# A router in four column groups with its own end of the out projection, early weights for the closing gate, and the first expert's context products ahead of its latents

## The chip, the core and the metric

The kernel runs on one core of one Trainium2 chip. TensorE (PE) multiplies, VectorE (DVE) and ScalarE (ACT) work on its results, GpSimd (POOL) issues the indirect transfers and takes powers, SyncE (SP) issues the other transfers. The metric is the device time of one execution in microseconds, the median over executions.

## What is computed

One layer of a hybrid diffusion backbone in fp32, over 256 context and 1024 latent tokens of 1024 channels. Both sub-layers, cut to what the change touches:

```python
mix = (g_a * o_a + g_b * o_g) @ w_out
x = x + gt_m * rms_norm(mix, g_post_mix)

h = rms_norm(x, g_pre_ffn) * (1.0 + sc_f) + sh_f
x = x + gt_f * rms_norm(ec_ffn(h, w_router, w1, w3, w2), g_post_ffn)

def ec_ffn(h, w_router, w1, w3, w2):
    aff = jax.nn.softmax((xt @ w_router).astype(jnp.float32), axis=-1)
    top_v, top_i = lax.top_k(aff.T, cap)
    xs = jnp.take(xt, top_i, axis=0)
    hid = jax.nn.silu(jnp.einsum('ecd,edf->ecf', xs, w1)) * jnp.einsum('ecd,edf->ecf', xs, w3)
    ye = jnp.einsum('ecf,efd->ecd', hid, w2) * top_v[..., None].astype(h.dtype)
    out = jnp.zeros((n, D), h.dtype).at[top_i.reshape(-1)].add(ye.reshape(-1, D))
```

There are 16 experts; each takes 32 context and 128 latent tokens. gt_f, the closing gate, is one sixth of the modulation, silu(c) times w_mod plus a bias.

## The kernel before

The program is a row of stages, written out by hand for each engine; a stage of an engine begins when the other engines have ended the one before (`begin`, `end`). Within a stage each engine runs its instructions in the order of its function, and semaphores are the only link. Three stages matter here.

**The out projection** (`pe_out`, `act_out`, `dve_out`, `sp_out`) runs over NT = 10 tiles of 128 tokens, the first two of them context. For a tile t, TensorE turns the mixed rows (`mix_turn`, L2183), ScalarE and VectorE split them into a high and a low part (`tile_high`, L2261; `tile_low`, L2349), and TensorE multiplies them with w_out in two halves of 512 columns (`project`, L2196, 24 matmuls each: three products of split parts for each of 8 blocks of channels). ScalarE squares the result (`square_mix`), VectorE scales it and adds the input row (`residual`, L2358 to L2369), ScalarE squares that (`square_x1`), and VectorE normalises it (`normal`, L2374 and L2379), with the inverse root taken on GpSimd. TensorE turns the normalised rows (`turn`, L2210), ScalarE and VectorE keep four blocks each with gain and shift (`keep_h2`, L2283 and L2388), and TensorE routes them: `route` (L2222) is 8 fp32 matmuls, 16 instructions, whose stationary operand is a block of 128 tokens and whose moving operand is a window of 128 columns of the router's weights, of which 16 count. `soft` on VectorE and ScalarE makes a softmax of them over the experts (L2394 to L2400, exponential L2289), `turn_aff` (L2230) turns the 16 affinities of each token and `keep_aff` (L2296) keeps them. The steps of several tiles are interleaved: in iteration t TensorE projects tile t, routes t - 2, turns the affinities of t - 3, turns the mixed rows of t + 1 and the normalised ones of t - 1. Three iterations behind the last projection finish the rest. At the end of iterations 5 to 8 VectorE also takes eight of the best context tokens of each expert (`best_eight`).

**Top-k** (`dve_topk`, `pe_topk`, `act_topk`, `sp_topk`). VectorE takes the best 128 latents in 16 rounds of eight (`best_eight`: L2453, L2454, L2456). TensorE turns the context choices, then computes the closing gate's two rows of modulation (L2518, L2519) from weights that SP loads at the start of the stage, turns the first four experts' gathered context rows (`turn_ctx_slots`, L2693), runs `contexts(0, 0)` (L2712), spreads the gate rows over the partitions (L2528), once VectorE has multiplied them with a gain after its round 12 (L2481), and turns the latents' values and indices (L2531, L2532). ScalarE and VectorE then join the two halves of the latents, and GpSimd gathers the first expert's rows.

**The experts** (`pe_moe`, `act_moe`, `dve_moe`, `sp_moe`). For expert e and product i (0 and 1: the halves of w1 and w3; 2: w2) `latents` (L2761) multiplies the 128 latent rows, both operands split, and `contexts` (L2712) the 32 context rows, as 32 matmuls with 32 stationary columns that go to four groups of PSUM partitions by turns. Each pair of weight halves lands in a fixed place (`pair_raw[i]`, `load_pair`), ScalarE and VectorE split it in chunks through a ring of six (L2822, L2917). `contexts(e, 0)` and `(e, 1)` stand between the latents' products of their expert, except that those of expert 0 stand ahead of them all. Between `contexts(e, 1)` and `(e, 2)` ScalarE keeps the result (`keep_ctx`, L2834), TensorE turns it (`turn_ctx`, L2743), and ScalarE and VectorE make the hidden rows (`silu_ctx`, L2841; `hidden_ctx`, L2930).

In the iteration the order on TensorE is

```python
project(t, 0); route(t - 2); turn_aff(t - 3); mix_turn(t + 1); project(t, 1); turn(t - 1)
```

## Time and profile before

| | |
|---|---|
| median of 3 executions | 2634.69 us (2630.0 to 2635.04) |
| the profiled execution | 2633.41 us |
| its span, first to last instruction | 2631.6 us |
| TensorE busy | 2487.8 us (95%) |
| VectorE busy | 1801.2 us (68%) |
| ScalarE busy | 1374.5 us (52%) |
| mean granted TensorE clock | 0.972 of full speed |

A timeline row gives the start in microseconds from the span's start, the duration (for several merged instructions from the first start to the last end), the engine, the line of the source, the operation with what it writes and reads, its shape and the count; in brackets the idle time before it and who ended it. A row of a table by stretches gives the window, its length, the busy time and in brackets the instructions of TensorE, its weight loads, VectorE, ScalarE and GpSimd, then the granted clock, the busy share of the DMA engines and GB/s.

### The profile page before, as it was taken

The page shows a single profiled execution, that of the slowest core. Times are in us where ns is not written, and L with a number is a line of the kernel's source. Part 1 is how long each engine was busy: PE and PEld are TensorE (multiplying, and loading weights), DVE is VectorE, ACT ScalarE, POOL GpSimd, SP SyncE. Part 2 cuts the span into 40 slices and gives each one's busy share as a digit, 9 for nine tenths or more (in the row PEclk, how much of TensorE's full clock was granted, in tenths as well). Part 3 has the DMA queues.
Part 4 walks back from the last instruction along what each step waited for, and adds up shares of the span by engine and source line. Part 5 has one row for each costly group of instructions (what it writes and reads, how often), then busy time and mean ns, then how long its engine had stood idle before and what let it go on. Part 6 is the DMA issues. An engine that isn't in the chain of part 4 may idle for free.

```text
span 2631.6 us, 38194 instructions
## 1 busy us (share of the span) xinstructions
PE 2487.8 (95%) x14959; PEld 1893.9 (72%) x14959; DVE 1801.2 (68%) x2841; ACT 1374.5 (52%) x2391; POOL 306.7 (12%) x313
## 2 busy tenths in 40 slices
PE   7999799999999999999999999996999999999994
PEld 3574499999788587676767887873677777777773
DVE  2654678888578635757677878557767777677775
ACT  2543467777445424444345553432766666666663
POOL 1441101110000001010101001000101101110011
PEclk8999899999999999999999999997999999999997
DMA  9320000000433301001013336527688988889886
GB/s 319 124 94 33 0 1 1 1 1 1 97 96 81 103 17 36 21 25 32 3 39 85 88 73 161 189 100 280 206 314 287 309 311 279 310 286 315 289 283 210
DMA packets 180996, 361.85 MB, mean 138 GB/s; under 512 B 9626, under 2 KB 41964, under 8 KB 178770
## 3 DMA queue, kind: packets, MB, share of 16 engines
q1 hardware_dynamic: 167036, 308.84, 33.2%
q0 software_dynamic: 13216, 50.34, 8.4%
q8 instruction: 119, 1.95, 0.3%
q14 instruction: 59, 0.48, 0.1%
q10 hardware_dynamic: 566, 0.24, 0.0%
HBM read 304.35 MB, written 38.27 MB: 130 GB/s over the span
## 4 chain that ended last, share of the span: by engine, by line
PE 62%; issue 22%; DMA 8%; DVE 5%; ACT 2%; POOL 1%; SPq 0%; POOLq 0%; DVEq 0%; ACTq 0%
PE ps L1210 15%; PE ps L1658 7%; PE ps L851 7%; DMA ffn_scratch<-WK 7%; PE ps L823 5%; PE ps L1618 5%; PE ps L228 5%; PE ps L2196 4%; PE ps L1721 2%; PE ps L1704 1%; PE ps L1632 1%; PE ps L2761 1%; DMA R<-in_w_mod_dram 1%; PE ps L1681 1%; PE ps L1602 1%
## 5 line engine op out<-in xcount | busy, mean ns | idle before, releaser
L2822 ACT ACTIVATE RWr<-R 128x1024 fp32r<-128x1024 f32 x384 | 377.9, 1054 | 73.7 <-PE ps L2761 69.8
L2917 DVE TENSOR_TENSOR W_low<-R,RWr 128x1024 fp32r<-128x1024 f32 x256 | 301.4, 1220 | 77.3 <-ACT RWr L2822 75.2
L2761 PE MATMUL ps<-RWr,R1r 128*128 128x512 f32 x1024 | 329.6, 396 | 6.0 <-DVE R1r L2905 4.3
L2761 PEld LDWEIGHTS ps<-RWr,R1r 128*128 128x128 f32 x1024 | 193.0, 188 | 58.4 <-issue 14.2
L1210 PE MATMUL ps<-W_high,tile_high 128*128 128x512 f32 x560 | 220.5, 394 | 9.2 <-DVE W_low L1315 6.4
L1210 PE MATMUL ps<-W_low,tile_high 128*128 128x512 f32 x560 | 219.6, 392 | 0.0
L1210 PE MATMUL ps<-W_high,tile_low 128*128 128x512 f32 x560 | 219.5, 392 | 0.0
L1658 PE MATMUL ps<-R3r 128*128 128x512 f32 (+1 forms) x640 | 188.4, 371 | 2.9 <-issue 2.9
L2917 DVE TENSOR_TENSOR tile_high<-R,RWr 128x1024 fp32r<-128x1024 f32 x128 | 150.9, 1220 | 29.9 <-ACT RWr L2822 29.6
L2761 PE MATMUL ps<-RWr,R3r 128*128 128x512 f32 x512 | 167.8, 399 | 0.0
L1244 ACT ACTIVATE tile_high<-R 128x512 fp32r<-128x512 f32 x140 | 87.5, 627 | 136.6 <-PE ps L1210 132.0
L823 PE MATMUL ps<-W_high,R3r 128*128 128x256 f32 x768 | 152.2, 294 | 0.0
L2761 PE MATMUL ps<-W_low,R1r 128*128 128x512 f32 x384 | 150.4, 392 | 0.0
L228 PE MATMUL ps<-RW,R 128*128 128x512 f32 x320 | 142.5, 599 | 0.0
L1618 PE MATMUL ps<-R,RW 128*128 128x512 f32 (+1 forms) x384 | 140.5, 521 | 0.0
L1658 PEld LDWEIGHTS ps<-R3r 128*128 128x128 f32 x640 | 116.5, 190 | 23.8 <-issue 3.8
L1210 PEld LDWEIGHTS ps<-W_high,tile_high 128*128 128x128 f32 x560 | 106.2, 190 | 34.8 <-issue 12.8
L1833 ACT ACTIVATE R3r<-R 128x512 fp32r<-128x512 f32 x80 | 50.0, 629 | 154.1 <-PE ps L1658 154.1
L2712 PE MATMUL ps<-R 128*32 128x256 f32 x2048 | 121.4, 390 | 5.6 <-ACTq L2548 4.2
L823 PEld LDWEIGHTS ps<-W_high,R3r 128*128 128x128 f32 x768 | 124.3, 195 | 0.9
L1210 PEld LDWEIGHTS ps<-W_high,tile_low 128*128 128x128 f32 x560 | 106.1, 189 | 22.3
L1210 PEld LDWEIGHTS ps<-W_low,tile_high 128*128 128x128 f32 x560 | 106.0, 189 | 21.8
(380 smaller groups left out, 5266.0 us busy)
## 6 DMA issues: line engine op xcount, KB each, us to landing
R<-in_w_dram SPq DMA_DIRECT2D x96, 2048.0 KB, 13.3
RW<-RW POOLq DMA_DIRECT2D x16, 1024.0 KB, 7.0
RW<-in_w_in_dram SPq DMA_DIRECT2D x11, 1024.0 KB, 5.9
R<-in_w_mod_dram SPq DMA_DIRECT2D x5, 2048.0 KB, 13.5
RW<-in_w_in_dram SPq DMA_DIRECT2D x5, 2048.0 KB, 9.0
RW<-in_w_mod_dram SPq DMA_DIRECT2D x4, 2048.0 KB, 11.8
WK<-in_w_mod_dram SPq DMA_DIRECT2D x3, 2048.0 KB, 7.9
mix_scratch<-R SPq DMA_DIRECT2D x10, 512.0 KB, 3.0
```

The costliest lines, as they stand in the source:

```text
L228: m = pe.matmul(out, lhs(k), Wslot[slot][:, k, off:off + width], start=(k == 0), stop=(k == KD - 1))
L823: m = pe.matmul(ps[:, b * 2 * P:(b + 1) * 2 * P], kT[a][:, g, b * P:(b + 1) * P], qst[g][c_][:, hp * 2 * P:(hp + 1) * 2 * P], start=(n == ...
L851: m = pe.matmul(ps[:, 7 * BANK + j * VW:7 * BANK + (j + 1) * VW], probs[u % 3][:, b, j * P:(j + 1) * P], vv[:, b, g * VW:(g + 1) * VW], st ...
L1210: i = pe.matmul(bank(q % BANKS), row_parts[a][:, m % 4, k, :], Wsplit[b][:, HALF_K * (C % 2) + k, :], start=(c not in (1, 5) and k == 0 an ...
L1244: act.activation(row_parts[0][:, m % 4, :, :], src, ACT.Copy).then_inc(S("tile_high"), 1)
L1618: m = pe.matmul(bank((2 if n == 1 else 0) + a, w), Wslot[gla_u % 2][:, k, a * DK:(a + 1) * DK], hT[:, k, c0:c0 + w], start=(k == 0), stop= ...
L1658: m = pe.matmul(bank(2 + n % 2, joint_width(h)), half[a][s][:, k % 4, :], w[b][:, k, 0:joint_width(h)], start=(k == 0 and z == 0), stop=(k ...
L2196: m = pe.matmul(bank(b), x[i][:, k, :], w[j][:, k, :], start=(k == 0 and n == 0), stop=(k == KD - 1 and n == 2))
L2712: m = pe.matmul(ps[c_ * CAP_CTX:(c_ + 1) * CAP_CTX, 4 * BANK + cols:4 * BANK + cols + CQ], x, pair_raw[i][c_ // 2][:, k, (c_ % 2) * CQ:(c_ ...
L2761: m = pe.matmul(bank(bank_of(e, i, j)), stat[a][:, k, :], w[b][:, k % 2, :], start=(k == 0 and z == 0), stop=(k == KD - 1 and z == 2))
L2822: act.activation(ring_high[n % RING], pair_raw[i][j][:, 2 * q:2 * q + 2, :], ACT.Copy).then_inc(S("weights_high"), 1)
L2917: dve.tensor_tensor(ring_low[n % RING], pair_raw[i][j][:, 2 * q:2 * q + 2, :], ring_high[n % RING].bitcast(F32), ALU.subtract).then_inc(S( ...
```

## The change

- The router's matmul has its operands exchanged: the stationary one is now a block of router weights, 32 columns of which 16 count, the moving one 128 tokens. Block k goes to column group k mod 4, so the sums stand in four groups of 32 partitions of one bank. ScalarE copies them (`keep_logit_sums`), and one fp32 matmul with `sel_e`, a folded identity, adds the groups and turns them at once (`logits`). Softmax and the turn of the affinities follow as before, a tile later on ScalarE and VectorE.
- The last two tiles get banks of their own (`logits_at`, `aff_at`), and what follows the last projection is written out instead of three more iterations. VectorE's `keep_h2` of tile 8 moves behind the residual of tile 9.
- The closing gate's weights are loaded on SP in iterations 3 and 6 of the out projection, to places of `pair_raw`. Its product on VectorE follows round 9 instead of round 12, TensorE spreads all four rows into four banks, ahead of `contexts`.
- `contexts(0, 0)` and `(0, 1)` and the turn of their result stand in top-k, ahead of the turn of the chosen values; `contexts(0, 2)` stands ahead of the latents of expert 0. SP loads the pairs of expert 0 by halves, behind the modulation rows whose weights lie in the same places. The third pair of expert 1 waits for the splits of the third pair of expert 0.

```diff
-        wr = sb("wr", [P, KD * NE + P - NE])
+        wr = sb("wr", [P, KD, GROUP])
+        sel_e = sb("sel_e", [P, NE])
...
+        EARLY_BY = {g2_u: 2, g2_u + 1: 3}
...
+            ch(dve.tensor_reduce(sel_e[:, :], ident[:, :].rearrange("p (c m) -> p m c", c=4)[:, 0:NE, :], AX, ALU.add))
...
+        def logits_at(t):
+            return (t - LAST_TWO) * BANK if t >= LAST_TWO else 7 * BANK + P
+
+        def aff_at(t):
+            return (t - LAST_TWO + 2) * BANK if t >= LAST_TWO else 7 * BANK
...
+                if t == 3:
+                    load_closing(sp, 0)
+                if t == 6:
+                    sp.wait_ge(S("mix_turned"), 4)
+                    load_closing(sp, 1)
...
                 pe.wait_ge(S("h2_kept_act"), t + 1)
                 pe.wait_ge(S("h2_kept_dve"), t + 1)
                 if t >= 1:
-                    pe.wait_ge(S("aff_made"), t)
+                    pe.wait_ge(S("logit_sums_kept"), t)
                 else:
                     pe.wait_ge(S("rows_kept"), 4)
                 for k in range(KD):
 
-                    m = pe.matmul(bank(6, P), h2T[t % 2][:, k, :], wr[:, k * NE:k * NE + P], start=(k == 0), stop=(k == KD - 1))
+                    c_ = k % 4
+                    m = pe.matmul(ps[c_ * GROUP:(c_ + 1) * GROUP, 6 * BANK:6 * BANK + P], wr[:, k, :], h2T[t % 2][:, k, :], start=(k < 4), stop=(k >= 4))
...
+            def logits(t):
+                pe.wait_ge(S("logit_sums_kept"), t + 1)
+                if t >= LAST_TWO:
+                    pe.wait_ge(S("out_banks_free"), NT)
+                elif t >= 1:
+                    pe.wait_ge(S("router_exp"), t)
+                pe.matmul(ps[:, logits_at(t):logits_at(t) + NE], logit_sums[t % 2], sel_e[:, :], start=True, stop=True).then_inc(S("logits_turned"), 1)
...
-            for t in range(NT + 3):
-                if t < NT:
-                    project(t, 0)
+            for t in range(NT):
+                project(t, 0)
                 if t < 2:
...
-                if 0 <= t - 2 < NT:
+                if t >= 2:
                     route(t - 2)
-                if 0 <= t - 3 < NT:
-                    turn_aff(t - 3)
                 if t + 1 < NT:
                     mix_turn(t + 1)
-                if t < NT:
-                    project(t, 1)
+                project(t, 1)
                 if t == 0:
                     pe_bcast(pe, 2, 6)
-                if 0 <= t - 1 < NT:
+                if t >= 3:
+                    turn_aff(t - 3)
+                if t >= 2:
+                    logits(t - 2)
+                if t >= 1:
                     turn(t - 1)
+
+            route(NT - 2)
+            turn(NT - 1)
+            turn_aff(NT - 3)
+            logits(NT - 2)
+            route(NT - 1)
+            logits(NT - 1)
+            turn_aff(NT - 2)
+            turn_aff(NT - 1)
...
+            def keep_logit_sums(t):
+                act.wait_ge(S("routed"), t + 1)
+                if t >= 2:
+                    act.wait_ge(S("logits_turned"), t - 1)
+                act.activation(logit_sums[t % 2], bank(6, P), ACT.Copy).then_inc(S("logit_sums_kept"), 1)
...
+                if t >= 4:
+                    keep_aff(t - 4)
+                if t >= 3:
+                    soft(t - 3)
                 if t + 1 < NT:
                     tile_high(t + 1)
-                if t < NT:
-                    square_mix(t)
-                if 0 <= t - 1 < NT:
+                if t >= 2:
+                    keep_logit_sums(t - 2)
+                square_mix(t)
+                if t == NT - 1:
+                    keep_aff(t - 3)
+                if t >= 1:
                     keep_h2(t - 1)
-                if t < NT:
-                    square_x1(t)
+                square_x1(t)
+
...
+            keep_logit_sums(NT - 2)
+            soft(NT - 3)
+            keep_h2(NT - 1)
+            keep_aff(NT - 3)
+            soft(NT - 2)
+            keep_logit_sums(NT - 1)
+            keep_aff(NT - 2)
+            soft(NT - 1)
+            keep_aff(NT - 1)
...
+            for t in range(NT):
                 if t == 1:
                     keep_row(3)
-                if 0 <= t - 2 < NT:
-                    soft(t - 2)
+                if t >= 3:
+                    soft(t - 3)
...
-                if 0 <= t - 1 < NT:
+                if 1 <= t < NT - 1:
                     keep_h2(t - 1)
-                if t < NT:
-                    residual(t)
-                    normal(t)
+                residual(t)
+                if t == NT - 1:
+                    keep_h2(t - 1)
+                normal(t)
...
+            soft(NT - 3)
+            keep_h2(NT - 1)
+            soft(NT - 2)
+            soft(NT - 1)
...
+        ROW_BANK, SPREAD_BANK = (2, 5), (0, 3, 5, 2)
...
-                if r == 12:
+                if r == 9:
...
-                s_ = (g2_u + n) % 2
-                pe.wait_ge(w_full[s_], w_ready[g2_u + n])
-                if n == 0:
-                    pe.wait_ge(S("chosen"), 2)
+                pe.wait_ge(w_full[slot[g2_u + n]], w_ready[g2_u + n])
                 for k in range(KD):
-                    pe.matmul(bank(5 * n, BLK, 2), cS[:, k, :], Wslot[s_][:, k, :], start=(k == 0), stop=False)
...
             turn_ctx_slots(pe, 0)
-            contexts(pe, 0, 0)
-            pe.wait_ge(S("gates_moved"), 2)
-            pe.wait_ge(S("slots_kept_act"), 1)
+            pe.wait_ge(S("gates_moved"), 3)
+            pe.wait_ge(S("chosen"), 2)
             for n in range(4):
                 j, h = n // 2, n % 2
-                if n >= 2:
-                    pe.wait_ge(S("rows_kept"), 4 + n - 1)
-                pe.matmul(bank(6 - n % 2), pick[:, j, :], grow[:, h * BLK:(h + 1) * BLK], start=True, stop=True).then_inc(S("rows_spread"), 1)
+                pe.matmul(bank(SPREAD_BANK[n]), pick[:, j, :], grow[:, h * BLK:(h + 1) * BLK], start=True, stop=True).then_inc(S("rows_spread"), 1)
+            contexts(pe, 0, 0)
+            contexts(pe, 0, 1)
+            pe.wait_ge(S("rows_kept"), 4 + 4)
+            turn_ctx(pe, 0)
...
+                act.activation(G2b[j][:, h * BLK:(h + 1) * BLK], bank(SPREAD_BANK[n]), ACT.Copy).then_inc(S("rows_kept"), 1)
+            keep_ctx(act, 0)
+            silu_ctx(act, 0)
...
+            load_half(sp, 0, 0, 0)
+            load_half(sp, 0, 1, 0)
+            sp.wait_ge(S("mod_row"), NU + 1)
+            load_half(sp, 0, 0, 1)
+            load_half(sp, 0, 1, 1)
+            sp.wait_ge(S("mod_row"), NU + 2)
+            load_pair(sp, 0, 2)
...
+        closing = (pair_raw[0][1], pair_raw[2][0])
+
+        def load_closing(sp, n):
+            [(src, c0, width, _)] = units[g2_u + n]
+            sp.dma_start(closing[n], src[:, c0:c0 + width].rearrange("(k p) n -> p k n", p=P)).then_inc(w_full[slot[g2_u + n]], 16)
+
+        def load_half(sp, e, i, j):
+            src, half = ((w1[0][e], i), (w3[0][e], i))[j] if i < 2 else (w2[0][e], j)
+            sp.dma_start(pair_raw[i][j], src[:, half * BLK:(half + 1) * BLK].rearrange("(k p) n -> p k n", p=P)) \
+                .then_inc(S(f"pair_landed{i}"), 16)
...
-                    if e == 1 and i < 2:
+                    if e == 1:
...
+            return 3 * e + h + 1 if e else (2, 3, 1)[h]
...
-            contexts(pe, 0, 1)
+            contexts(pe, 0, 2)
             turn_slots(0)
...
-                turn_ctx(e)
+                if e:
+                    turn_ctx(pe, e)
...
-                contexts(pe, e, 2)
+                if e:
+                    contexts(pe, e, 2)
...
+            hidden_ctx(0)
```

TensorE, iteration 8 of the out projection, between its two projections and behind the second. In the names, WK holds the turned normalised rows, wr the router weights, R and RW other buffers. Before:

```order
L2222 MATMUL ps<-wr,WK 128x128 [waits aff_made,h2_kept_dve,h2_kept_act]
L2222 MATMUL ps<-wr,WK 128x128 x7
L2230 MATMUL ps<-ident,R 16x128 [waits aff_kept,aff_made]
L2183 MATMUL ps<-ident,R 128x128 [waits h2_kept_dve,h2_kept_act]
L2183 MATMUL ps<-ident,R 128x128 x7
```

Now:

```order
L2241 MATMUL ps<-WK,wr 32x128 [waits logit_sums_kept,h2_kept_dve,h2_kept_act]
L2241 MATMUL ps<-WK,wr 32x128 x7
L2201 MATMUL ps<-ident,R 128x128 [waits h2_kept_dve,h2_kept_act]
L2201 MATMUL ps<-ident,R 128x128 x7
...
L2259 MATMUL ps<-ident,R 16x128 [waits aff_kept,aff_made]
L2250 MATMUL ps<-sel_e,R 128x16 [waits router_exp,logit_sums_kept]
L2228 MATMUL ps<-ident,WK 128x128 [waits mixT_dve,xhat_made]
L2228 MATMUL ps<-ident,WK 128x128 x7
```

The route has changed its operands, the affinity turn has moved behind the second projection, and the logits matmul is new there.

VectorE, last tile of the out projection. Before:

```order
L2388 TENSOR_SCALAR WK<-ps,A,modT 128x128 [waits dve_chain,routed,x_turned]
L2388 TENSOR_SCALAR WK<-ps,A,modT 128x128 [waits dve_chain] x3
L2358 TENSOR_TENSOR st<-st 128x1 [waits dve_chain,mix_squared]
L2359 TENSOR_SCALAR st<-st 128x1 [waits dve_chain]
L2365 SCALAR_TENSOR_TENSOR WK<-ps,st,WK 128x512 [waits dve_chain,x1_stored1,out_rstds]
```

Now:

```order
L2416 TENSOR_TENSOR st<-st 128x1 [waits dve_chain,mix_squared]
L2417 TENSOR_SCALAR st<-st 128x1 [waits dve_chain]
L2423 SCALAR_TENSOR_TENSOR WK<-ps,st,WK 128x512 [waits dve_chain,x1_stored1,out_rstds]
L2423 SCALAR_TENSOR_TENSOR WK<-ps,st,WK 128x512 [waits dve_chain]
L2427 TENSOR_TENSOR WK<-WK 128x1024 [waits dve_chain,rows_landed4]
L2446 TENSOR_SCALAR WK<-ps,A,modT 128x128 [waits routed,x_turned,x1_made]
L2446 TENSOR_SCALAR WK<-ps,A,modT 128x128 [waits dve_chain] x3
L2432 TENSOR_SCALAR st<-st 128x1 [waits dve_chain,x_sumsq]
```

`keep_h2` of tile 8 (L2388, now L2446) stands between the residual and the normalisation.

TensorE, top-k stage, behind the modulation rows. Before:

```order
L2693 MATMUL ps<-ident,WK 128x128 [waits ctx_rows_gathered]
L2693 MATMUL ps<-ident,WK 128x128 x7
L2712 MATMUL ps<-R 32x256 [waits rows_scaled,pair_landed0,slots_kept_dve,slots_kept_act]
L2712 MATMUL ps<-R 32x256 x31
L2528 MATMUL ps<-R,WK 128x512 [waits slots_kept_act,gates_moved]
L2528 MATMUL ps<-R,WK 128x512
L2528 MATMUL ps<-R,WK 128x512 [waits rows_kept] x2
L2531 MATMUL ps<-ident,R 128x16 [waits chosen]
...
L2712 MATMUL ps<-R 32x256 [waits chosen,stage_done_pool,pair_landed1,stage_done_dve,stage_done_act]
L2712 MATMUL ps<-R 32x256 x31
L2726 MATMUL ps<-ident,WK 128x128 [waits rows_kept,rows_gathered0]
```

Now:

```order
L2590 MATMUL ps<-R,WK 128x512 [waits chosen,gates_moved]
L2590 MATMUL ps<-R,WK 128x512 x3
L2793 MATMUL ps<-R 32x256 [waits rows_scaled,pair_landed0,slots_kept_dve,slots_kept_act]
L2793 MATMUL ps<-R 32x256 x31
L2793 MATMUL ps<-R 32x256 [waits pair_landed1]
L2793 MATMUL ps<-R 32x256 x31
L2802 MATMUL ps<-ident,carry 128x128 [waits ctx_kept,rows_kept]
L2802 MATMUL ps<-ident,carry 128x128 x3
L2597 MATMUL ps<-ident,R 128x16 [waits chosen]
...
L2793 MATMUL ps<-R,WK 32x256 [waits chosen,hidden_made,stage_done_pool,pair_landed2,stage_done_dve,stage_done_act]
L2793 MATMUL ps<-R,WK 32x256 x31
L2817 MATMUL ps<-ident,WK 128x128 [waits rows_gathered0]
```

The spread (L2528, now L2590) stands ahead of `contexts` (L2712, now L2793), of which two are now ahead of the turn of the chosen values (L2531, now L2597), and the third is the one ahead of the first latents' turn.

## Rows read from the trace of the kernel before

**Rows 1.** table by stretches: out projection, top-k twice, experts

```profile
1640.00:1722.00 82.00, 82.00 (x455) 69.78 (x454) 42.10 (x86) 32.98 (x73) 6.61 (x12) 1.00 0.43 161
...
1793.00:1803.00 10.00, 1.02 (x25) 0.90 (x26) 8.67 (x26) 1.19 (x4) 1.09 (x1) 0.50 0.76 263
1803.00:1821.00 18.00, 18.00 (x42) 3.44 (x41) 17.17 (x41) 0.00 (x0) 0.00 (x0) 0.91 1.05 389
...
1900.00:1950.00 50.00, 50.00 (x374) 37.81 (x373) 36.28 (x37) 33.86 (x42) 7.92 (x5) 1.00 0.90 305
```

**Rows 2.** timeline of TensorE, out projection, iteration 8: start, duration, row

```profile
1749.30 1.95 PE L2222 MATMUL ps<-wr,WK 128*128 128x128 f32 x16
1751.18 0.39 PE L2230 MATMUL ps<-ident,R 128*16 128x128 f32 x2
1751.50 1.09 PE L2183 MATMUL ps<-ident,R 128*128 128x128 f32 x8
```

**Rows 3.** timeline of TensorE: matmuls with 32 stationary columns, and two before them

```profile
153.99 1.92 PE L356 MATMUL ps<-WK 128*32 128x512 f32 x16
...
1890.65 0.39 PE L2761 MATMUL ps<-tile_high,R3r 128*128 128x512 f32 x1
1890.87 0.39 PE L2761 MATMUL ps<-RWr,R3r 128*128 128x512 f32 x1
1891.19 3.66 PE L2712 MATMUL ps<-R,WK 128*32 128x256 f32 x64
```

**Rows 4.** timeline of VectorE, out projection: normalisation of two tiles in turn

```profile
1737.06 0.75 DVE L2379 TENSOR_SCALAR WK<-WK,st 128x1024 f32<-128x1024 f32 x1 [0.72 <-POOL st L2328]
...
1752.06 0.75 DVE L2379 TENSOR_SCALAR WK<-WK,st 128x1024 f32<-128x1024 f32 x1 [0.72 <-POOL st L2328]
```

**Rows 5.** timelines of ScalarE, VectorE and TensorE, tail of the out projection

```profile
1774.11 0.19 ACT L2269 ACTIVATION_READ_ACCUMULATOR WK<-ps 128x1 f32 x1
...
1776.10 0.16 DVE L2358 TENSOR_TENSOR st<-st 128x1 f32<-128x1 f32 x1
...
1781.37 0.15 DVE L2374 TENSOR_SCALAR st<-st 128x1 f32<-128x1 f32 x1 [1.29 <-ACT WK L2274]
...
1787.14 3.79 PE L2222 MATMUL ps<-wr,WK 128*128 128x128 f32 x16 [2.12 <-ACTq L2285]
```

**Rows 6.** timeline of VectorE, top-k stage: first instruction, one round, products, last

```profile
1793.40 0.17 DVE L2464 CAST R<-R 16x32 f32<-16x32 uint32 x1 [1.21 <-ACTq L223]
...
1822.45 0.69 DVE L2453 MAX8 R<-R 48x8 f32<-48x512 f32 x1
...
1824.74 1.50 DVE L2481 TENSOR_TENSOR R<-ps,WK 2x512 f32<-2x512 f32 x2
...
1832.98 0.22 DVE L2486 TENSOR_SCALAR R<-R 16x128 f32<-16x128 f32 x1
```

**Rows 7.** timeline of TensorE, top-k stage

```profile
1802.84 8.73 PE L2518 MATMUL ps<-RW,cS 128*2 128x512 f32 x16 [8.21 <-DMA RW<-in_w_mod_dram]
...
1812.45 7.03 PE L2518 MATMUL ps<-RW,cS 128*2 128x512 f32 x16
...
1825.67 5.88 PE L2712 MATMUL ps<-R 128*32 128x256 f32 x64 [4.22 <-ACTq L2548]
...
1836.55 0.87 PE L2532 MATMUL ps<-ident,R 16*128 16x16 f32 x4
...
1839.71 5.68 PE L2712 MATMUL ps<-R 128*32 128x256 f32 x64 [1.37 <-DVEq L223]
```

**Rows 8.** timeline of ScalarE: the table load ahead of the first exponential

```profile
1663.69 1.28 ACT L2289 ACT_TABLE_LOAD   x1 [2.22 <-DVE st L2397]
1664.99 0.28 ACT L2289 ACTIVATE R<-ps,st 128x16 f32<-128x16 f32 x1
```

**Rows 9.** timelines of TensorE and VectorE, end of expert 0

```profile
1884.30 0.60 PE L2743 MATMUL ps<-ident,carry 128*128 128x128 f32 x4
...
1890.27 4.63 DVE L2917 TENSOR_TENSOR W_low<-R,RWr 128x1024 fp32r<-128x1024 f32 x4 [0.30 <-ACT RWr L2822]
```

109 lines of the change are left out of this document (55 added, 54 removed).

## The prediction

> **What bounds the kernel now.** I read the busy time and granted clock by stretch first, then the order of TensorE's instructions in one iteration of the out projection, then the same iteration on VectorE, then every engine through the top-k stage. From 1640 to 1722 us TensorE is busy 82.00 of 82 us, and again 50.00 of 50 from 1900 on [rows 1]: there whatever TensorE does not have to do comes off the end. Between lie two stretches where it idles and others set the time: the tail of the out projection and the top-k stage. In top-k VectorE's sixteen rounds run without a break to 1833.2 [rows 6]; the reader should see that TensorE then turns the chosen values only at 1836.55, because it is still spreading the gate rows [rows 7]. T stands below for the start of that stage, 1793.40 [rows 6].
>
> **The out loop.** An iteration has 48 projection matmuls, two sets of eight transposes, a route and an affinity turn. The route takes 1.88 us (1749.30 to 1751.18), the turn 0.32 [rows 2]. The new route has the same 16 instructions, but with 32 stationary columns in four column groups. No such piece of 128 moving columns exists in this trace. At 512 columns 16 instructions took 1.92 us, at 256 columns 64 took 3.66, so 0.120 and 0.057 us each [rows 3]. The price halves with the columns, so I take 0.03, or 0.50 us a route. The bounds are 0.43 (a quarter of 1.7) and 0.91 (no gain below 256 columns). The added logits matmul loads 128 columns and moves 16; the nearest row is the affinity turn, 0.32, and I take 0.30, bounds 0.15 and 0.45. An iteration thus gets 1.88 - 0.50 - 0.30 = 1.08 us shorter where TensorE sets it. The 16 instructions come in changed tiling twice an iteration. At 1891.19 the first grouped instruction starts 0.32 us after the last full one (1890.87), where two full ones stand 0.22 apart [rows 3]: 0.1 us, inside the 0.50. The Trainium skill, TensorEngine Tiling (Array Packing), Key Properties, says that changing the tiling mode drains the engine. By that a switch would cost a matmul's 0.39 less its 0.22 spacing, 0.17 instead of 0.10 us, and two in each of 8 iterations some 1 us in all: 2617.9. The row's step of 0.32 speaks for the smaller.
>
> VectorE is the second limit. From one latent tile's normalisation to the next (1737.06 to 1752.06) it takes 15.00 us [rows 4], just what TensorE takes, and in iterations 6 to 8 it also has a round of the context top-k. All its waits there are for partners inside its own loop, one of them ScalarE's copy of the affinities, 0.3 us by the exponential of the same size [rows 8], which the new order puts ahead of the exponential. So iterations 6 to 8 win 0.3 us each, not 1.08. Iterations 2 to 5 have no such round and win 4 x 1.08 = 4.3; iteration 9 has no next tile to wait for and wins 1.88 + 0.32 - 0.50 = 1.7 until its last projection, as turn and logits stand behind it. Together **7.0 us**, from 4.5 (0.68 an iteration, nothing in 6 to 8) to 9.
>
> **The tail.** ScalarE's squares of the last tile end at 1774.30, but VectorE starts the residual at 1776.10, behind keep_h2 of tile 8 [rows 5]. In the new order the residual is first: minus 1.8. keep_h2 (1.75) then lies in the 1.29 us wait for ScalarE, and sticks out 0.5. The last route is busy for 3.79 us at the lower clock, twice an iteration's 1.95 [rows 2, 5]; the new one should take twice 0.50. The new steps behind it are ScalarE's copy, some 0.36 with its wait, and a logits matmul at the lower clock, 0.55, twice the 0.30 less its end. That gives -1.8 + 0.5 - 2.7 + 0.9 = **-3.1 us** (bounds -2.0 and -3.6). Out projection in all: -10.1.
>
> **The top-k stage.** The modulation matmuls no longer wait 8.21 us for weights [rows 7]; they start when four 4 KB loads land, by my estimate at T + 3.5 (SP issues them in the first 1.2 us, and 4 us more would not matter). They take 8.73 + 0.95 + 7.0 + 1.0 = 17.7, the context transposes 1.0: done at T + 22. That alone wins nothing, since VectorE's rounds set the stage. Its two products now come after 10 rounds instead of 13. A round takes 2.29 us (1822.45 to 1824.74); 1824.74 is T + 31.3, and 3 rounds less is T + 24.5, with the products done at T + 26.0 [rows 6]. From there TensorE spreads four rows without waiting (8 instructions of 512 columns at 0.44 = 3.5), runs contexts 0 and 1 (3.66 each at full clock), and starts at the lower clock after 4 us of idleness, which in the old contexts cost 5.88 - 3.66 = 2.2 [rows 3, 7]. End at T + 39.0; ScalarE's copy 0.7 and four transposes 0.7 give T + 40.4. VectorE's indices are ready at T + 39.8, so they do not bind. The turn of the chosen values starts at T + 40.4 instead of T + 43.15: **-2.8 us**. Bounds: -3.3, where VectorE binds, and +2.9, if everything from T + 26 runs at the rates of 5.88 and twice 0.44. ScalarE now computes a SiLU between, whose table load takes 1.28 us with the exponential 0.02 behind it [rows 8]. It overlaps TensorE's four transposes; load from T + 39.7, SiLU 0.4, done at T + 41.4, and ScalarE is needed for the halves at T + 40.4 + 0.87 = T + 41.3: no more than 0.1 late. The Trainium skill, ScalarE: Activation LUTs, What ACT_TABLE_LOAD costs, has a drain of 1380 ns on top of the load. By that page the SiLU would end 1.5 us after ScalarE is needed and the gain of the stage would be 1.3 us, the time 2618.3; the row shows no such drain.
>
> The gather of the first latents stays covered: contexts (0, 2) stands where contexts (0, 1) took 5.68 us [rows 7]. The weights are not late: at 389 GB/s [rows 1] a half of 2.1 MB takes 5.4 us, so pair 0 is in by T + 26, pair 1 too, and pair 2 by T + 37. Two of SP's issues now wait for modulation matmuls, at about T + 13 and T + 21, and before that two halves, 10.8 us, are still moving. In the out loop the two closing loads stand on SP ahead of the next tile's load, 5.4 us against an iteration of 14: nothing waits. If the loads of rows were later than that, the residual would be. The reduction of the identity in the front takes some 0.2 us on VectorE where it waits for ScalarE anyway: nothing.
>
> **The first expert.** contexts (0, 2), 3.66 us, and the turn of its hidden rows, 0.43, (four transposes, 0.60 busy, overlapping the next piece) leave the latents [rows 3, 9]. TensorE would be at expert 1's first matmul, which now follows contexts (0, 2) at 1894.8, 4.1 us sooner. VectorE has that chunk of weights 1.22 us after 1890.27, less the 0.4 it is freed, at 1891.1, where TensorE comes at 1890.7: TensorE waits 0.4. So **-3.7 us** (bounds -3.0 and -4.1). After that TensorE is busy without a gap and the rest moves along.
>
> **Sum**: -10.1 - 2.8 - 3.7 = -16.6. The profiled execution took 2633.4 (span 2631.6); 2633.4 - 16.6 = 2616.8. It lies 1.3 below the median of the runs shown, 2634.7, which themselves spread from 2630.0 to 2635.0. What a measurement can tell from no change is about 0.2%, 5 us.
>
> **The rivals.**
> 1. The groups do not run side by side at 128 columns: the change of the router does nothing but add logits. Then 0.3 in each of 8 iterations and 0.9 in the tail are added, and -1.3 from the reordered residual stays: +2.0 instead of -10.1, so 2628.9. Against it: [rows 3] at both widths. Chance 0.06.
> 2. VectorE, not TensorE, paces all iterations once TensorE is shorter: 0.3 instead of 1.08 in 2 to 5, 3.1 less: 2620. For: 15.00 on both engines. Against: the 15.00 holds a round of the context top-k, and iterations 2 to 5 have none. Chance 0.15.
> 3. TensorE is late in top-k, since contexts now stand before the turn of the chosen values; at the lower rates the turn starts at T + 46, and 5.7 us of the gain go: 2622.5. For: a granted clock of 0.50 from 1793 [rows 1]. Chance 0.13.
> 4. Slower: the clock stays at 1.2 GHz from T through the first expert's 72 matmuls. Modulation, 16.0 us at full clock, then ends at T + 35.5, the transposes 2 later, spread (7.0) and contexts (14.6) at T + 59.1, copy and turn at T + 61.1: 18 late instead of 2.8 early. The 72 matmuls, 0.228 us each at full clock, double, of which 1.9 is paid today: 14.5 more. 2633.4 - 10.1 - 3.7 + 18.0 + 14.5 = 2652.1. It decides against the change once the lower clock costs 16.6 us more than the forecast has. Against: the clock was 0.91 from 1803 to 1821 with the same matmuls, and they now come without a gap. Chance 0.03.
>
> **The numbers.** The forecast has the remaining 0.63: **2617 us**. The range takes in rivals 2 and 3, the bounds of route and top-k, and the spread of the runs: 2611 to 2626. Faster by over 0.2%: forecast, rivals 2 and 3 and half of rival 1, 0.94; within 0.2% 0.03; slower 0.03.
>
> **What would show it.** Each of the routes as one piece of 16 of 0.5 to 0.6 us; iterations 2 to 5 at 14.0 us and 6 to 8 at 14.7; top-k starting 10 us earlier; VectorE's products after round 10; the turn of chosen values 40 to 41 us into the stage; TensorE without contexts between expert 0 and 1 and waiting 0.4 us there. The prediction is wrong if routes stay above 1 us, if TensorE idles for pair 0 or 1 in top-k, or if VectorE's round of top-k waits.

## The result, and the profile after

The changed kernel takes **2625.38 us** (median, 2621.79 to 2627.69) against 2633.21 for the kernel before in the same rounds: a ratio of 0.9971, 95% interval 0.9962 to 0.9979, 7.8 us less. The forecast was 16.6 less, 2617. The profiled execution has a span of 2625.9 us against 2631.6. The table splits these 5.7 us at six places that both traces have, so that each row is one stretch ("before, to" and "after, to" are its ends in us); T is again VectorE's first instruction of top-k, and "turn" is TensorE's turn of an expert's gathered rows.

| stretch | before, to | after, to | measured | forecast |
|---|---|---|---|---|
| ahead of the out projection | 1623.40 | 1622.23 | -1.2 | 0 |
| to its last projection matmul | 1772.80 | 1765.76 | -5.9 | -7.0 |
| to T | 1793.40 | 1784.01 | -2.35 | -3.1 |
| to the first expert's turn | 1845.33 | 1838.04 | +2.1 | -2.8 |
| to the turn for the third expert | 1931.07 | 1919.51 | -4.3 | -3.7 |
| to the turn for the last expert | 2537.97 | 2532.14 | **+5.7** | 0 |
| to the end | 2631.6 | 2625.9 | +0.1 | 0 |

Against the forecast's 16.6 the profile lacks 10.9 us: 5.7 in the experts, 4.9 in top-k, 1.1 in the out loop and 0.8 in its tail, less 1.2 ahead of the out projection and 0.6 in the first two experts.

The timeline of TensorE in iteration 5 of the out projection, which answers to [rows 2]:

```profile
1686.40 0.39 PE L2214 MATMUL ps<-R2r,R1r 128*128 128x512 f32 x1
1686.72 0.65 PE L2241 MATMUL ps<-WK,wr 128*32 128x128 f32 x16
1687.29 1.09 PE L2201 MATMUL ps<-ident,R 128*128 128x128 f32 x8
...
1693.47 0.39 PE L2214 MATMUL ps<-R2r,R1r 128*128 128x512 f32 x1
1693.79 0.39 PE L2259 MATMUL ps<-ident,R 128*16 128x128 f32 x2
1694.11 0.40 PE L2250 MATMUL ps<-sel_e,R 128*128 128x16 f32 x2
1694.36 1.07 PE L2228 MATMUL ps<-ident,WK 128*128 128x128 f32 x8
```

The route is there in one piece and takes 0.57 us to the next start (1686.72 to 1687.29), where it took 1.88. The logits take 0.25.

TensorE in top-k, which answers to [rows 7], and the granted clock there (second fence; the number ahead of the last two):

```profile
1786.44 9.89 PE L2583 MATMUL ps<-R,cS 128*2 128x512 f32 x16 [1.19 <-DMA WK<-in_g_post_ffn_dram]
...
1797.20 7.03 PE L2583 MATMUL ps<-R,cS 128*2 128x512 f32 x16
...
1810.09 7.19 PE L2590 MATMUL ps<-R,WK 2*128 2x512 f32 x8 [3.89 <-DVEq L2550]
1817.21 9.92 PE L2793 MATMUL ps<-R 128*32 128x256 f32 x128
1827.95 0.63 PE L2802 MATMUL ps<-ident,carry 128*128 128x128 f32 x4 [0.82 <-ACT carry L2877]
1828.51 0.28 PE L2597 MATMUL ps<-ident,R 16*128 16x16 f32 x1
...
1832.39 5.71 PE L2793 MATMUL ps<-R,WK 128*32 128x256 f32 x64 [2.21 <-DVE WK L3017]
1838.04 1.09 PE L2817 MATMUL ps<-ident,WK 128*128 128x128 f32 x8
```

```profile
1794.00:1808.00 14.00, 12.20 (x34) 2.63 (x32) 13.38 (x32) 1.66 (x4) 0.00 (x0) 1.00 1.04 386
1812.00:1822.00 10.00, 10.00 (x55) 3.89 (x57) 9.55 (x22) 2.39 (x4) 0.00 (x0) 0.50 0.93 340
```

The reader is to see that spreading (L2590) starts when the forecast said, T + 26.1, but takes 7.2 us where it had 3.5, and that the first two context products (128 instructions) take 9.9: 17.1 together, where the forecast had 13.0. The turn of the chosen values starts at 1828.51, T + 44.5, not T + 40.4.

The loss that the forecast did not have at all is in the experts, and no wait shows it. The groups of TensorE's instructions by line, first of the kernel before (1990 to 2500 us), then of the change (the same window):

```profile
L2761 PE MATMUL ps<-RWr,R3r 128*128 128x512 f32 x352 | 114.6, 397 | 0.0
L2761 PE MATMUL ps<-W_low,R1r 128*128 128x512 f32 x261 | 101.8, 390 | 0.0
L2712 PE MATMUL ps<-R 128*32 128x256 f32 x1408 | 80.5, 380 | 0.0
L2712 PE MATMUL ps<-R,WK 128*32 128x256 f32 x676 | 38.8, 381 | 0.0
```

```profile
L2844 PE MATMUL ps<-RWr,R3r 128*128 128x512 f32 x352 | 115.7, 400 | 0.0
L2844 PE MATMUL ps<-W_low,R1r 128*128 128x512 f32 x259 | 101.9, 394 | 0.0
L2793 PE MATMUL ps<-R 128*32 128x256 f32 x1368 | 78.4, 380 | 0.0
L2793 PE MATMUL ps<-R,WK 128*32 128x256 f32 x704 | 40.3, 380 | 0.0
```

The last numbers of a row are the busy time in us, the mean of one in ns, and the idle time ahead of the group. The latents' matmuls take 3 to 4 ns more each, the contexts' take the same 380 or 381, and there is no idle time. So it is not the clock, nor a wait. Two neighbouring turns, before and after, give the **period** of an expert, 46.34 and 46.76 us:

```profile
1977.41 1.04 PE L2726 MATMUL ps<-ident,WK 128*128 128x128 f32 x8
...
2023.75 1.04 PE L2726 MATMUL ps<-ident,WK 128*128 128x128 f32 x8
```

```profile
1966.28 1.04 PE L2817 MATMUL ps<-ident,WK 128*128 128x128 f32 x8
...
2013.04 1.04 PE L2817 MATMUL ps<-ident,WK 128*128 128x128 f32 x8
```

From the third turn on, all periods of a profile agree within 0.03 us, except each fourth, which has the next context rows' turn in it (47.8 and 48.3). Over 144 such matmuls an expert, 0.43 us are 3 ns for each.

### The profile page after: what moved, and what is told of

The parts are those of the page before. It is cut to its first block and busy times, and to the rows that moved or that the text cites. A ratio compares the mean times of both kernels' runs of the same rounds, so it can differ in the third digit from the quotient of the medians.

```text
span 2625.9 us, 38260 instructions
## 1 busy us (share of the span) xinstructions
PE 2485.7 (95%) x14979; PEld 1876.6 (71%) x14979; DVE 1801.2 (69%) x2842; ACT 1376.7 (52%) x2401; POOL 309.0 (12%) x313
## 5 line engine op out<-in xcount | busy, mean ns | idle before, releaser
L2793 PE MATMUL ps<-R 128*32 128x256 f32 x2048 | 119.7, 387 | 0.0
```

Of the source, the lines that this page charges most:

```text
L2793: m = pe.matmul(ps[c_ * CAP_CTX:(c_ + 1) * CAP_CTX, 4 * BANK + cols:4 * BANK + cols + CQ], x, pair_raw[i][c_ // 2][:, k, (c_ % 2) * CQ:(c_ ...
```

## The experiments

The table sets the runs side by side. The part ahead of the out projection is the same program in all of them, but its end lies between 1617.1 and 1625.5 us from the start of the span, and two kernels that are the same up to there, places included, differ by 7.8 (e10 at 1617.5, e15 at 1625.3); so the stretch from T to the end says more of one profile than its span does. Times of runs with an interval are medians; those of e4 and e9 to e12 are single executions, and only their periods are used. The kernel before, timed beside each of the runs, had a median of 2632.6 to 2633.2, except for e9 to e12, where its single execution took 2627.0.

| run | time | ratio, 95% interval | T to first turn | period | T to end |
|---|---|---|---|---|---|
| before | 2633.2 | | 51.9 | 46.34 | 838.2 |
| the change | 2625.4 | 0.9962 to 0.9979 | 54.0 | 46.76 | 841.9 |
| e1 before, tiles +128 B | 2636.0 | 1.0006 to 1.0023 | 50.9 | 46.77 | 844.2 |
| e2 change, old places | 2620.1 | 0.9938 to 0.9965 | 53.2 | 46.34 | 834.2 |
| e3 router alone, old places | 2623.4 | 0.9955 to 0.9979 | 53.1 | 46.34 | 837.8 |
| e5 e2, products sooner | 2618.8 | 0.9934 to 0.9961 | 50.0 | 46.34 | 832.9 |
| e6 e2, (0, 2) in top-k | 2624.7 | 0.9954 to 0.9978 | 52.3 | 46.34 | 836.9 |
| e7 e2, first expert back | 2622.2 | 0.9944 to 0.9971 | 49.2 | 46.34 | 833.8 |
| e8 e5 and e6 | 2621.7 | 0.9943 to 0.9970 | 48.7 | 46.34 | 832.7 |
| e13 change, tiles +256 B | 2623.0 | 0.9951 to 0.9977 | 53.3 | 46.34 | 834.3 |
| e14 before, tiles +256 B | 2632.6 | 0.9992 to 1.0009 | 52.2 | 46.34 | 837.6 |
| e15 e5 -256 B, product in top-k | 2617.5 | 0.9930 to 0.9954 | 48.7 | 46.34 | 830.3 |
| e16 e15, filled | 2615.9 | 0.9920 to 0.9944 | 48.6 | 46.34 | 830.4 |
| e17 the change again | 2627.4 | 0.9965 to 0.9983 | 53.3 | 46.76 | 841.1 |
| e18 e13's program again | 2621.8 | 0.9944 to 0.9972 | 53.2 | 46.34 | 834.9 |

**Place or program.** The change makes `wr` 64 bytes longer in each partition and adds `sel_e` of 64 bytes; all that is allocated behind them (WK, W_high, W_low, tile_high, tile_low) moves up by 128 bytes as one block. W_low and tile_high hold the low parts of the weights that the latents' matmuls read. e1 does only that to the kernel before, e2 undoes only that in the change, e4 takes e2's padding away. The edit of e1:

```diff
         wr = sb("wr", [P, KD * NE + P - NE])
+        pad = sb("pad", [P, 32])
```

and of e2 (e4 is the same without `pad`):

```diff
-        wr = sb("wr", [P, KD, GROUP])
+        wr = sb("wr", [P, KD * NE + NE])
         sel_e = sb("sel_e", [P, NE])
+        pad = sb("pad", [P, 80])
...
-                    m = pe.matmul(ps[c_ * GROUP:(c_ + 1) * GROUP, 6 * BANK:6 * BANK + P], wr[:, k, :], h2T[t % 2][:, k, :], start=(k < 4), stop=(k >= 4))
+                    m = pe.matmul(ps[c_ * GROUP:(c_ + 1) * GROUP, 6 * BANK:6 * BANK + P], wr[:, k * NE:k * NE + GROUP], h2T[t % 2][:, k, :], start=(k < 4), stop=(k >= 4))
```

> The kernel before with 128 bytes of unused memory behind the router's weights, and nothing else: WK, W_high, W_low, tile_high and tile_low start 128 bytes higher, where the change has them. In the profile of the change an expert takes TensorE 46.8 us against 46.3 before, in each of 15 experts, with no more waits; all of it is in the matmuls of 512 columns (24 of them 5.78 to 5.85 us against 5.73), and the contexts' 64 matmuls take 3.66 in both. Theory PLACE: this comes from where the tiles lie. Then this kernel too has experts of 46.8 us, the stages up to the out projection get about 1.2 us shorter as in the change, and the time is 5 to 6 us above the kernel before, about 2638.5. Rival PROGRAM: it comes from the changed order, waits or code of the expert stage. Then experts stay at 46.3 and the time is that of the kernel before, 2633 within 1.5.

> The changed kernel with the router's weights packed 16 columns apart again (a group's 32 stationary columns then hold the next 16 weights in their upper half, which sel_e's zeros drop) and 320 bytes of padding, so that WK and the split tiles lie where they lay before. Theory PLACE: experts take 46.3 us, 15 x 0.43 = 6.4 us come back and 1.2 are lost ahead of the out projection: 5.3 us below the changed kernel, about 2620. Rival PROGRAM: experts stay at 46.8 and the time is that of the changed kernel, 2625.5 within 1.5.

> As the changed kernel with packed router weights but without the padding: WK and the split tiles lie 320 bytes below the places of before, 448 below those of the change. Theory PLACE says that the expert's period depends on the place; which value this one gives (46.3 as before, 46.8 as in the change, or another) is not known. If it is 46.3 the place of before is not special; if it is another value, the matmuls' spacing changes by steps with the place. Rival PROGRAM: 46.8.

Two neighbouring turns of e1, then of e2:

```profile
1928.49 1.04 PE L2727 MATMUL ps<-ident,WK 128*128 128x128 f32 x8
...
1975.26 1.04 PE L2727 MATMUL ps<-ident,WK 128*128 128x128 f32 x8
```

```profile
1967.31 1.04 PE L2818 MATMUL ps<-ident,WK 128*128 128x128 f32 x8
...
2013.65 1.04 PE L2818 MATMUL ps<-ident,WK 128*128 128x128 f32 x8
```

PROGRAM fell: the old program has the longer period in the new places (46.77, 6.0 us more from T to the end), and the new program the old period in the old ones (7.7 less). e4 came out at 46.58 (2621.2 us), a third value. In the whole time e1 lost 3.5 us, where 5 to 6 were expected; the rest isn't explained. The next six runs ask what of the place counts.

> The kernel with products one round sooner (expert period 46.34 us, median 2618.8), and WK and the split tiles 128 bytes below the places of before; the other regions stay. So far the period by the distance from the places of before: 0 gives 46.34, +128 gives 46.77, -320 gives 46.58, and the start of the out projection came at 1622.6 to 1625.5, 1621.0 to 1622.2 and 1617.1. Theory RELATIVE: what counts is the distance between W_low and tile_high on one side and R1r, R3r and RWr, which share a matmul with them, on the other; zero (modulo 512 bytes) is the fast case of the expert stage, so this one is slower than 46.34. Rival ABSOLUTE: what counts is the address of the tiles themselves, and this one, 0 modulo 512, can give any value, 46.34 too.

> As the run before, 256 bytes below the places of before. RELATIVE: slower than 46.34, between 46.5 and 46.8. ABSOLUTE: no forecast.

> As the run before, 64 bytes below the places of before. RELATIVE: 46.4 to 46.6 if the effect grows with the distance, 46.34 if only distances of 128 bytes and more count.

> The kernel with products one round sooner, and all of memory behind the constants 128 bytes higher (R1, R2, R3, RW, the small tiles, WK and the split tiles), so that W_low and tile_high stand at the address that they have in the change, and at the distance from the other regions that they had before. RELATIVE: the period is 46.34. ABSOLUTE: it is the change's 46.77.

> The changed kernel with 128 bytes of unused memory behind sel_e and nothing else: WK and the split tiles lie 256 bytes above the places of before (the change has them 128 above). By the runs so far the period of an expert goes by that distance modulo 256 bytes: 0 gives 46.34, 64 and 192 give 46.57 to 46.58, 128 gives 46.77. Theory PLACE MODULO 256: 46.34, and 15 x 0.43 = 6.4 us less than the changed kernel (2625.4) if the stages ahead stay: 2619. Rival: only places at or below the old ones are fast: 46.77, 2625.

> The kernel before with 256 bytes of unused memory behind the router's weights. Expert period 46.34 by both of the theories above. Open is the part ahead of the out projection: it began at 1623.4 in the profile of before, at 1622.6 to 1625.5 in four runs with the places of before, at 1617.5 with the places 256 lower. If that comes from the place modulo 512 bytes, this kernel begins it near 1617.5 and is 5 to 6 us faster than before, 2627; if it is chance, or comes from the address itself, it is at 2633.

e9 to e12 are e5 (below), e13 is the change and e14 the kernel before, with another size of `pad` and nothing else; e12 has 32 columns of padding ahead of R1, so that everything from R1 on moves. Periods by the distance from the old place: -320 bytes 46.58, -256 46.34, -128 46.77, -64 46.58, 0 46.34, +128 46.77, +256 46.34 (e13, e14), and 46.34 in e12, where W_low stands at the change's address but at the old distance from the other regions. So RELATIVE holds, modulo 256 bytes, for its main claim; e10's expectation of 46.5 to 46.8 missed, since 256 is a whole turn. Both of the 46.58 stand at 192 modulo 256, and no run had 64, of which e13's expectation speaks too. By the sizes in the kernel, R3r begins 81920 bytes behind R1r, RWr 122880 and, in the old layout, W_low 179712: all whole multiples of 256. The part ahead of the out projection did not follow the place: e14 began it at 1622.8 and is as fast as the kernel before; e10's 1617.5 (2613.5 us in its one run) was chance.

e13's median, 2.4 us under the change's from another chip, was less than the 7.6 us of the traces. Two more runs put both on one chip.

> The changed kernel itself, on the same chip and among the same rounds as the next one. From the start of top-k to the end its profile had 841.9 us, the same kernel with 128 bytes of padding (tiles 256 above the old places) 834.3, yet the medians of the two, 2625.4 and 2623.0, came from different chips and stand 2.4 apart. If the 7.6 us hold in the whole time, this one is 6 to 8 us slower than the next; if something ahead of the out projection is shorter in the change's places by as much as the medians say, 2 to 3 us.

> The changed kernel with 128 bytes of padding, beside the unpadded one: 6 to 8 us less than that if only the expert stage goes by the place, 2 to 3 us if the part ahead of the out projection loses by it. By their profiles' stretch from the start of top-k: 834.3 against 841.9.

They took 2627.4 and 2621.8 us: 5.6 apart. Their own profiles have 841.1 and 834.9 from T to the end, 6.2 apart, not 7.6: the two profiles compared before differed by chance too, in the clock of top-k (54.0 against 53.3 us to the first turn) and of the first expert (below). So the difference arrives in the time nearly whole, and why e13's median stood only 2.4 under the change's stays open.

**The router alone.**

> The kernel before with the new router and the new end of the out projection alone, tiles in the places of before; closing weights, top-k stage and first expert as before. From the profile of the change the out projection gains 5.9 us up to its last projection matmul and 2.35 from there to the start of top-k, 8.2 in all, where the forecast had 10.1. If the two changes behind it are worth nothing else to the out stage: top-k starts 8.2 us earlier, and since that stage and the experts are the old ones, the time is 2633.2 - 8.2 = 2625. If the early loads of the closing weights disturb the out projection in the change (rival LOADS), this kernel gains up to 10.1: 2623.

It is the diff up to the end of `dve_out` without the loads of closing weights, with e2's packing. The out projection took 161.8 us to T, as in the change (161.8), against 170.0: the router is worth 8.2, and the early loads cost it nothing. T to the end is 837.8, the old 838.2. LOADS fell by the trace; the medians alone (9.2 less) would not have told it from its rival.

**The first expert.** e7 puts its products back where they were.

> The changed kernel with tiles in the places of before, and the first expert's contexts put back: (0, 1) ahead of its latents, the turn of the up rows, their SiLU and product and (0, 2) inside and behind the expert. The forecast gave that move 3.7 us in the first expert; by it this kernel is at 2623.8. Theory PAID BACK: what leaves the expert, 4.3 us, stands in top-k ahead of the turn of the chosen values (contexts (0, 1), ScalarE's copy with a wait of 0.82 and four transposes, at the lower clock) and delays it by the same 4.3: without it the turn is bounded by VectorE, 39.8 us into the stage, contexts (0, 1) covers the gather, and the time is that of the changed kernel in these places, 2620.1 within 1.

PAID BACK holds. The turn of the chosen values comes at T + 40.0, VectorE's bound, not T + 44.2; the first expert's turn comes 4.1 us sooner; and what the expert then takes more leaves 0.3 us between them from T to the end. e7's median is 2.1 us above e2's, more than the 1 that was expected, but their intervals overlap. In these surroundings the trace gives the move no worth.

**Top-k.** e5 has `if r == 8:` for `if r == 9:`. e6 makes `hidden_ctx(0)` inside top-k and moves `contexts(pe, 0, 2)` there from the head of `pe_moe`; e8 is both, and e15 is e5 with the first of these lines alone, in places 256 bytes lower:

```diff
             ch(dve.tensor_copy(first, bank(2, 2 * NE)))
+            hidden_ctx(dve, 0)
...
             pe.matmul(bank(3, 2 * NE), reverse, second, start=True, stop=True).then_inc(S("halves_met"), 1)
+            contexts(pe, 0, 2)
             pe.wait_ge(S("chosen"), 4)
             end(pe, "pe")
```

> The changed kernel with its tiles in the places of before (2620.1 in the run before this one), and VectorE's two products of gate rows one round of top-k sooner. The modulation rows are ready 21.2 us into the stage, so VectorE does not wait for them; spreading can start 2.3 us sooner and TensorE is idle 1.6 us ahead of it, not 3.9 to 4.3. Theory GAP: the granted clock falls to 0.50 behind that idle stretch and costs 3.6 us in spreading and some 2 in the contexts; with the shorter gap it stays at 1.0, spreading takes 3.5 us instead of 7.2, and the turn of the chosen values is bounded by VectorE at 39.8 us into the stage instead of 44.5: 4.7 us less, 2615.4. Rival PATTERN: the clock falls anyway, then only the 2.3 us are won: 2617.8. Rival ELSEWHERE: the turn of the chosen values is late for another reason than spreading and contexts: 2620.

> The changed kernel with tiles in the places of before, and the first expert's gated hidden context rows made on VectorE inside top-k, behind the copy of the chosen values, with contexts (0, 2) right behind TensorE's reversal matmul and ahead of the wait for the indices. In the change contexts (0, 2) waits 2.21 us for that product, takes 5.4 to 5.7 at the lower clock, and the turn of the gathered rows stands behind it, although the gather, issued at 1831.96 of the change's profile and 4.4 us long, should be in at 1836.4 and the turn starts at 1838.04. Theory LATE PRODUCT: 1.6 us are won, 2618.5. Rival: the gathered rows are in only when contexts (0, 2) ends, nothing is won: 2620.

> The two edits of the runs before together: products one round sooner, and product and contexts (0, 2) inside top-k. If both hold (GAP and LATE PRODUCT), the turn of the chosen values comes 4.7 us sooner, and contexts (0, 2) is done before the gather has landed, so that the turn of the gathered rows waits for the gather alone: 4.7 + 1.6 = 6.3 less than 2620.1, 2613.8. If the lower clock stays (PATTERN): 2.3 + 1.6, 2616.2. If TensorE's idleness ahead of the first latents' matmuls then costs clock in the first expert, 1 to 2 us of it go.

> Products one round sooner, tiles 256 bytes below the places of before (2613.5 in its single run), and VectorE's gated hidden context rows of the first expert made inside top-k behind the copy of the chosen values, while contexts (0, 2) stays at the start of the expert stage, so that no engine's stage boundary waits for it (in the run where it stood inside top-k, ScalarE and VectorE began to split the first weights 5 us late, which cost more than it won). Contexts (0, 2) then starts at the boundary, 1 us sooner, and the turn of the gathered rows is bounded by the gather, 1.2 us sooner. 1 us less: 2612.5. Rival: that 1 us is lost in the first expert as lower clock, 2613.5.

> As the run before, with 16 matmuls of the identity with itself (128 columns, into a free bank, their result unused) between TensorE's turn of the context rows and spreading, so that TensorE is not idle there. Theory GAP: the granted clock then stays at 1.0, spreading takes 3.5 us instead of 6.5 to 6.9, and VectorE bounds the turn of the chosen values at 39.8 us into the stage, not 40.9: 1.1 us less than the run before. Rival PATTERN: the clock falls all the same, and the fillers end where spreading begins: no difference.

e5: spreading starts 2.3 us sooner and takes 6.5 instead of 7.2, the turn of the values comes at T + 40.9, 3.3 sooner. That lies between PATTERN's 2.3 and GAP's 4.7; the clock did not stay at 1.00, as GAP had it, but was at 0.50 from 0.7 us into spreading. Of the 3.3, 1.3 are left from T to the end, since the first expert happened to be longer by 1.6 (below).

e6 lost where it should have won. ScalarE's timeline in it (L2930 splits the first weights):

```profile
1832.17 0.19 ACT L2627 ACTIVATE WK<-ps 128x32 f32<-128x32 f32 x1
1838.12 3.90 ACT L2930 ACTIVATE RWr<-R 128x1024 fp32r<-128x1024 f32 x4 [5.76 <-PEq L227]
```

The other engines begin the expert stage when TensorE has ended top-k, so contexts (0, 2), pulled ahead of that end, held up their first weights: the latents began at T + 61.1 instead of T + 58.6. e8 has the same fault, its latents begin at T + 56.2. With contexts (0, 2) behind the boundary again (e15) the first turn is at T + 48.7, 1.3 ahead of e5 as expected, the latents begin at T + 54.0, and it is the gather that ends the wait for the turn. Its time of 2617.5 is still 5 above the 2612.5 expected, which had been reckoned from e10's single execution.

e16 adds this behind `turn_ctx_slots(pe, 0)`:

```diff
+            for _ in range(16):
+                pe.matmul(bank(4, P), ident[:, :], ident[:, :], start=True, stop=True)
```

TensorE's timeline and the clock by stretches:

```profile
1804.75 3.74 PE L2589 MATMUL ps<-ident 128*128 128x128 f32 x32
1808.41 4.58 PE L2594 MATMUL ps<-R,WK 2*128 2x512 f32 x8
1812.92 9.55 PE L2797 MATMUL ps<-R 128*32 128x256 f32 x128
```

```profile
1804.00:1808.00 4.00, 4.00 (x38) 4.00 (x38) 3.61 (x8) 2.85 (x7) 0.00 (x0) 1.00 1.04 385
1808.50:1811.00 2.50, 2.50 (x6) 1.13 (x7) 2.40 (x7) 1.51 (x3) 0.00 (x0) 1.00 1.05 386
1811.50:1817.50 6.00, 6.00 (x46) 2.17 (x48) 5.76 (x13) 1.02 (x2) 0.00 (x0) 0.50 1.05 385
1818.00:1822.00 4.00, 4.00 (x80) 2.27 (x76) 3.83 (x9) 0.00 (x0) 0.00 (x0) 1.00 0.51 184
```

TensorE is never idle from 1804 to 1822, and the granted clock still falls to 0.50, 2.7 us into spreading, and rises again during the context products. GAP fell as the sole cause. The wait seems to have a part all the same: in e15, with it, the clock fell 0.8 us into spreading, and it stayed down for 10.2 us there and in e5 and e8, in e16 for 6.8. What was won by that (spreading 4.6 us instead of 6.4) the fillers took themselves, as they lasted 1.5 us beyond VectorE's products. The turn of the values came 0.16 us sooner. e16's median is the lowest of all, 17 us under the kernel before, but from T on its profile equals e15's, so its 1.6 us under e15 are no gain of the fillers.

## Why the prediction was wrong

**The failed step** is the last of the first-expert part: "After that TensorE is busy without a gap and the rest moves along". It is busy without a gap, but each expert has become 0.43 us longer, 5.7 us from the third turn to the last. The forecast read the edit of `wr` and `sel_e` as a matter of the router alone, and did not look at what is allocated behind them. e1, e2, e13 and e12 show the cause: where the moved block lies relative to R1r, R3r and RWr, from which the latents' matmuls read their other operands.

**The second miss is top-k**: -2.8 forecast, +2.1 measured to the first turn. The time from the products to the turn of the values was summed as 3.5 + 2 x 3.66 + 2.2 = 13.0 at nearly full clock; it took 7.2 + 9.9. The clock was 0.50 from 1809.3, ahead of spreading, to 1822.9, 5.7 us into the first context product; the mis-sized term is spreading, 3.7 of the 4.1 us, which the sum had at full clock. Rival 3 (lower rates, turn at T + 46) was the nearer description, for T + 44.5. A wait that the sum did not have came on top: contexts (0, 2) stood 2.21 us for VectorE's product, which follows VectorE's last instruction of top-k, and then ran 5.7 us at the lower clock ahead of the gathered rows; e15 takes 1.3 of it back. The cover that the forecast named was there, but it had become the longer of the two.

**The out loop**, -7.0 forecast and -5.9 measured, had its mechanism right. Iterations 3 to 8 end in turns at 1680.25, 1694.36, 1708.46, 1723.17, 1737.87 and 1752.57: 14.1 twice, then 14.7 as VectorE paces, as forecast. Mis-sized was the win of iterations 2 to 5, 1.08 each in the forecast; they won 0.93, 0.45, 0.82 and 0.84, then 0.53, 0.30 and 0.30. The route cost 0.57 and another 0.1 in the step to it, 0.67 against the 0.50 of the forecast; the affinity turn, now between full matmuls, 0.1 more, and in iteration 3 the turn waited 0.25 for VectorE. The last iteration won 1.70, as forecast. The step to a grouped instruction (1686.40 to 1686.72) is 0.32 us, so the row's value was right, and the drain that the Trainium skill has in TensorEngine Tiling (Array Packing), Key Properties, would have shown as 0.39; this trace does not bear it out.

**The tail** won 2.35 instead of 3.1. The residual starts 0.07 us behind the squares, 1.73 sooner, and the last route takes 1.08. Of the missing 0.75 us, 0.44 are one ScalarE instruction that the forecast left out: at the last tile the copy of the affinities (L2342) stands ahead of the exponential for which VectorE waits, and the exponential starts 0.48 us behind VectorE's instruction (L2457) instead of 0.04. The rest is 0.14 more for keep_h2, 0.15 for the last route with its new steps, and 0.07 for the residual.

```profile
1781.67 0.27 ACT L2342 ACTIVATE R<-ps 16x128 f32<-16x128 f32 x1 [1.24 <-PE ps L2259]
1781.97 0.27 ACT L2327 ACTIVATE R<-ps,st 128x16 f32<-128x16 f32 x1
```

**The first expert** gave -4.3 for -3.7, and the nearness is in part luck: 1.6 of it is a fall of the clock that this execution escaped (below), against some 0.9 lost by the longer period. Between e2 and e7, which differ by the move alone and both escaped it, the same stretch has 80.5 and 84.2 us, 3.6 apart, as forecast. But e7 also shows that this was no gain of the change as a whole: 4.1 us had been paid for it in top-k. Forecast in two separate terms, the move counted as won in one and as hidden in the other. The SiLU's table load was no obstacle:

```profile
1827.83 1.28 ACT L2884 ACT_TABLE_LOAD   x1
1829.12 0.38 ACT L2884 ACTIVATE w_lr<-ps 128x256 f32<-128x256 f32 x1
```

The function follows its load by 0.01 us. The Trainium skill, ScalarE: Activation LUTs, What ACT_TABLE_LOAD costs, adds a drain of 1380 ns; this trace shows none.

**The range**, 2611 to 2626, held the median of 2625.4 at its very edge, by the width for the rivals and not by its reasons. The changed kernel without the effect of place (e2, e13, e18) is at 2620 to 2623.

## What to carry to other kernels

When an edit changes the size of anything in memory, list what is allocated behind it, and compare the spacing of the same matmuls in a stage that the edit does not touch: a difference of 3 ns without a wait cost 5.7 us here, of the 8.2 that the new router had won. A step moved off an engine's full stretch into another stage is won only if its new place is off the path there; put both places into one sum. And do not lay a low granted clock to the wait ahead of it before a run with the wait filled has told the price of the wait from that of the work.

## What the hardware did that was not expected

**Matmul spacing goes with the relative place of operands.** With the block of WK, W_high, W_low, tile_high and tile_low 128 bytes, modulo 256, off its old distance from R1r, R3r and RWr, the 144 latents' matmuls of an expert (128 stationary columns, 512 moving, fp32r) took 3.0 ns more each, and at 192 bytes 1.7 ns more (0.24 us over 144). It is not only the matmuls that read a moved tile: the group on RWr and R3r, neither of which moved, went from 397 to 400 ns as well, while it alternates with matmuls that read W_low or tile_high. The contexts' matmuls of the third product read the moved WK and did not change (381 and 380). The out projection, whose projections read no moved tile, took 161.8 us in the change and in e2. The Trainium skill, TensorE: Matmul & The Clock Gate, Step-by-step: what each phase is for, says that loading the next weights takes no read bandwidth from the running matmul. That would leave no place for such an effect between moving and stationary operand; the runs show the effect, but as the block moved only as one, not which of its tiles counts, nor whether the effect lies between these two reads or between TensorE's reads and the other engines' accesses. That stays open.

**The clock falls by chance in the first expert.** Behind TensorE's wait of 1.90 us for the hidden rows, the next 24 matmuls took 7.3 us in the kernel before (a clock of 0.79 from 1877 to 1885), in e1, e4, e5, e9 to e12, e14 and e18, and 5.7 to 5.8 in the change, e2, e3, e6 to e8, e13 and e15 to e17. e13 and e18 are the same program; the window of these matmuls, first in e13, then in e18, with the granted clock ahead of the last two numbers:

```profile
1869.90:1877.30 7.40, 7.40 (x39) 6.21 (x38) 6.00 (x7) 5.47 (x8) 0.00 (x0) 1.00 0.71 260
```

```profile
1867.40:1874.80 7.40, 7.40 (x29) 5.92 (x28) 5.42 (x5) 4.50 (x5) 0.00 (x0) 0.77 0.68 250
```

It is 1.6 us of difference between executions, and 1.6 of the 4.3 us that the first experts seem to have won.
